# Dense expert gates built once for all first keys, half of them kept in DRAM, and one-hots without GpSimd

**Profiler page.** One profiled execution on the slowest core, in us unless ns is written; L12 is line 12 of the kernel. 1 busy time (PEld: TensorE's weight loads), 2 busy tenths in 40 slices (PEclk: granted clock), 3 DMA queues, 4 the chain that ended last, 5 costly groups with the idle time before them and its releaser, 6 DMA issues.

```text
span 3382.0 us, 30087 instructions
## 1 busy us (share of the span) xinstructions
PE 2753.0 (81%) x11262; PEld 2012.2 (59%) x11262; DVE 1795.9 (53%) x3124; ACT 880.4 (26%) x1876; POOL 1052.9 (31%) x504
## 2 busy tenths in 40 slices
PE   5988798799975697977935599939989697799777
PEld 3858687588865565644625543339844245688665
DVE  4756522338866667677677676660035442455212
ACT  2022222132233311111123311122145331334222
POOL 4713476311123222222233322243600105244241
PEclk9978799899975598988955599978969798899898
DMA  2210032138841199999952289923200102122221
GB/s 105 94 55 1 13 135 71 50 132 277 277 155 47 54 387 362 415 363 355 417 202 81 81 342 396 417 102 106 90 32 1 38 0 75 63 92 95 87 87 56
DMA packets 92384, 525.07 MB, mean 155 GB/s; under 512 B 10160, under 2 KB 10800, under 8 KB 47440
## 3 DMA queue, kind: packets, MB, share of 16 engines
q1 hardware_dynamic: 55376, 254.70, 20.6%
q0 software_dynamic: 36864, 268.45, 20.4%
HBM read 521.02 MB, written 2.10 MB: 155 GB/s over the span
## 4 chain that ended last, share of the span: by engine, by line
PE 56%; DVE 19%; DMA 17%; issue 5%; ACT 2%; POOL 1%; DVEq 0%; ACTq 0%; SPq 0%; POOLq 0%
PE psum L537 10%; PE psum L538 10%; PE psum L539 10%; DMA ring<-in_expert_uv,area 9%; PE psum L879 7%; DMA area<-in_expert_uv,area 6%; PE psum L894 5%; DVE H L1969 3%; DVE area L2000 2%; PE psum L1024 2%; PE psum L1013 2%; DMA ring<-in_expert_ut 2%; PE psum L1139 2%; DVE area L1985 1%; PE psum L1019 1%
## 5 line engine op out<-in xcount | busy, mean ns | idle before, releaser
L570 POOL TENSOR_TENSOR ring_rounded<-ring,ring_rounded 128x2048 fp32r<-128x2048 f32 (+3 forms) x97 | 436.1, 4496 | 319.0 <-ACT ring_rounded L576 314.7
L894 PE MATMUL psum<-XT,ring 128*128 128x256 f32 x2048 | 464.7, 385 | 81.4 <-ACT area L1396 73.1
L894 PEld LDWEIGHTS psum<-XT,ring 128*128 128x128 f32 x2048 | 390.6, 192 | 175.8 <-issue 114.3
L904 PE MATMUL psum<-ring,area 128*128 128x512 f32 x1024 | 468.6, 603 | 14.9 <-DMA ring<-in_expert_uv 11.1
L566 POOL TENSOR_TENSOR ring_rounded<-ring,vec 128x2048 fp32r<-128x2048 f32 x55 | 201.7, 3668 | 683.1 <-DMA ring<-in_stream 683.1
L879 PE MATMUL psum<-area 128*128 128x64 f32 x1024 | 233.4, 423 | 221.3 <-DVE area L2000 100.8
L538 PE MATMUL psum<-area_rounded,ring_rounded 128*128 128x512 f32 (+2 forms) x968 | 373.0, 385 | 0.0
L537 PE MATMUL psum<-XT_rounded,ring_rounded 128*128 128x512 f32 (+1 forms) x904 | 356.1, 394 | 10.6 <-DVE area_rounded L589 10.6
L2302 POOL DMA_INDIRECT ring<-in_expert_uv,area x154 | 153.6, 997 | 667.7 <-DVE H L1969 621.9
L879 PEld LDWEIGHTS psum<-area 128*128 128x128 f32 x1024 | 223.2, 331 | 231.8 <-issue 191.0
L539 PE MATMUL psum<-XT_rounded,ring_rounded 128*128 128x512 f32 (+1 forms) x904 | 353.9, 391 | 0.0
(11 more groups left out here) (376 smaller groups left out, 4094.5 us busy)
## 6 DMA issues: line engine op xcount, KB each, us to landing
ring<-in_stream SPq DMA_DIRECT2D x90, 1024.0 KB, 4.8
ring<-in_expert_ut SPq DMA_DIRECT2D x128, 512.0 KB, 7.3
ring<-in_expert_uv SPq DMA_DIRECT2D x128, 512.0 KB, 9.1
ring<-in_stream SPq DMA_DIRECT2D x4, 2048.0 KB, 8.0
ring<-in_stream SPq DMA_DIRECT2D x7, 512.0 KB, 3.4
ring<-in_expert_uv,area POOLq DMA_INDIRECT x154, 8.6
ring<-in_stream SPq DMA_DIRECT2D x3, 768.0 KB, 4.3
H<-in_x SPq DMA_DIRECT2D x1, 2048.0 KB, 7.9
```

What stands on the lines that cost most here:

```text
L570: pool.tensor_tensor(low, raw, high.bitcast(F32), ALU.subtract).then_inc(S("weights_split"), 1)
L894: ins = pe.matmul(bank[:, 0:TD], DU[:, i % DS, c, :], XD[:, c, :], start=(c == 0), stop=(c == KC - 1))
L904: ins = pe.matmul(psum[2 * b + k][:], GD[:, i % HALF_I, b * P:(b + 1) * P], DV[:, i % DS, k * 512:(k + 1) * 512], start=(i == 0), stop=(i ...
```

**Timings so far.**

| | before |
|---|---|
| median of 3 runs | 3383.74 us (3378.74 to 3391.78) |
| the profiled execution, its own time | 3383.86 us |
| its span | 3382.0 us |
| busy PE / DVE / ACT / POOL, share of the span | 81% / 53% / 26% / 31% |
| granted TensorE clock, mean | 0.864 |
| bytes read from DRAM | 521.02 MB |
| gates of the first half | 971 to 1173 us of the span |
| down tiles 0 to 63 with up tiles 64 to 127 | 1173 to 1739 us |
| gates of the second half | 1739 to 1950 us |
| down tiles 64 to 127 | 1950 to 2210 us |

**Computes.**

```python
def peer_ffn(xn, w_query, sub_keys, expert_u, expert_v):
    ...
    scores = jnp.einsum("bshpd,hpnd->bshpn", q, sub_keys)          # 8 heads, 2 key sets, 128 keys each
    s_top, i_top = lax.top_k(scores, 16)
    cand = s_top[..., 0, :, None] + s_top[..., 1, None, :]
    cand_idx = i_top[..., 0, :, None] * 128 + i_top[..., 1, None, :]
    ...
    best, pos = lax.top_k(cand, 16)
    idx = jnp.take_along_axis(cand_idx, pos, axis=-1)
    gates = jax.nn.softmax(best, axis=-1)
    ...
    u, v = expert_u[it], expert_v[it]                               # 128 experts of 1024 for each token
    act = jax.nn.gelu(jnp.einsum("td,ted->te", xt, u), approximate=False)
    return jnp.einsum("te,ted->td", gt * act, v)
```

**Change tried.** The gates of all 128 first keys are built in one pass of 32 groups, ahead of down tile 0: the one-hot of first keys is 128 wide, and a group's product fills two PSUM banks (4 to 7 in turn) in place of one. VectorE applies the first half of each product as before. ScalarE copies the second half to SBUF, and SyncE stores it to a DRAM tensor (32 stores of 256 KB). After up tile 127 the stored halves are read back into six buffers, and VectorE multiplies them into the activations from SBUF. The one-hots of second keys are made by VectorE for even groups (one comparison) and by ScalarE for odd groups (eight squares of 128 x 128 and the clipping), and none by GpSimd, which now only issues gathers, as far ahead as the five buffers allow. The plan has 16 sparse steps in the one build (8 before), none in the second place (16 before), and so 8 more beside the tiles. The one-hot of first keys has moved into two of the down tiles' buffers, so their first loads wait for the end of the build.

```diff
@@ -150,8 +150,9 @@
 PAIRS = ([("sparse", 0, 0)] + [("dense", b, 2 * n) for b in range(2) for n in range(PH // 2)]
          + [("sparse", 0, 2)] + [("sparse", 0, 4), ("sparse", 0, 6)] + [("sparse", 1, 2 * n) for n in range(PH // 2)])
 STEPS_START = 9 * PAIR_STEPS
-STEPS_FIRST = 8
-STEPS_SECOND = 16
+STEPS_FIRST = 16
+STEPS_SECOND = 0
+STORED = 6
 STEPS_TOTAL = NSP + 2
 
 
@@ -373,7 +374,8 @@
         DV = ring_flat[:, DS * D:2 * DS * D].rearrange("p (s d) -> p s d", s=DS)
         UV = [ring_flat[:, 6144 + 2048 * r:8192 + 2048 * r] for r in range(3)] + [region(2048, 2048), region(10240, 2048)]
         HOT_J = region(8192, 2, BANK_T, NKEY)
-        HOT_I = [region(29184, BANK_T, HALF_I), region(30720, BANK_T, HALF_I)]
+        HOT_I = ring_flat[:, 3072:5120].rearrange("p (s t i) -> p s t i", s=2, t=BANK_T)
+        KEPT = [region(29184, 512), region(30720, 512)] + [region(8192 + 512 * n, 512) for n in range(4)]
         IOTA = stats[:, 128:256]
         GD = region(12288, HALF_I, TD)
         IDX = region(28672, NSP).bitcast(U32)
@@ -481,6 +483,7 @@
         YP = region(10240, TB, D)
         FQ = region(14336, TB, D)
 
+        kept = nc.dram_tensor("kept_gates", (GROUPS, P, 512), F32).ap()
         block = ctx.enter_context(nc.Block())
 
         STAGE_ENGINES = 3
@@ -868,16 +871,17 @@
                     ins = pe.transpose(psum[6 + b][:, n * P:(n + 1) * P], DSEL[b][:, n, :], ident)
                 ins.then_inc(S("sel_turned"), 1)
 
-            def gates_build(half):
+            def gates_build():
+                pe.wait_ge(S("gelu_done"), HALF_I)
                 for g in range(GROUPS):
-                    bank, n = psum[6 + g % 2], GROUPS * half + g
-                    if n >= 2:
-                        pe.wait_ge(S("gates_applied"), n - 1)
-                    pe.wait_ge(S("hot_i"), n + 1)
-                    pe.wait_ge(S("hot_j"), n + 1)
+                    if g >= 2:
+                        pe.wait_ge(S("gates_applied"), g - 1)
+                    pe.wait_ge(S("hot_i"), g + 1)
+                    pe.wait_ge(S("hot_j_act" if g % 2 else "hot_j_dve"), g // 2 + 1)
                     for t in range(BANK_T):
-                        ins = pe.matmul(bank[:, t * HALF_I:(t + 1) * HALF_I], HOT_J[:, g % 2, t, :],
-                                        HOT_I[g % 2][:, t, :], start=True, stop=True)
+                        bank, at = psum[4 + 2 * (g % 2) + t // 4], t % 4 * NKEY
+                        ins = pe.matmul(bank[:, at:at + NKEY], HOT_J[:, g % 2, t, :], HOT_I[:, g % 2, t, :],
+                                        start=True, stop=True)
                     ins.then_inc(S("hot_used"), 1)
 
             def up_tile(i):
@@ -910,11 +914,10 @@
                     sel_transposes(0)
                 up_tile(i)
             sel_transposes(1)
-            gates_build(0)
+            gates_build()
             for i in range(HALF_I):
                 down_tile(i)
                 up_tile(HALF_I + i)
-            gates_build(1)
             for i in range(HALF_I, NKEY):
                 down_tile(i)
             stage_end(pe, 3)
@@ -1395,15 +1398,26 @@
                         bank = psum[i % 6]
                     act.activation(GD[:, i % HALF_I, :], bank[:, 0:TD], ACT.Gelu).then_inc(S("gelu_done"), 1)
 
-            def hots_act(half, every):
-                for g in range(GROUPS):
-                    n, hot = GROUPS * half + g, HOT_J[:, g % 2, :, :]
-                    act.wait_ge(S("key_apart"), n + 1)
-                    act.activation(hot, hot, ACT.Square).then_inc(S("apart_squared"), 1)
-                    act.wait_ge(S("apart_squared"), n + 1)
-                    act.activation(hot, hot, ACT.Relu, scale=-1.0, bias=V("ones", 0, 1)).then_inc(S("hot_j"), 1)
-                    if g % every == every - 1:
-                        sparse_act()
+            def hot_act(g):
+                hot = HOT_J[:, g % 2, :, :]
+                if g >= 2:
+                    act.wait_ge(S("hot_used"), g - 1)
+                for t in range(BANK_T):
+                    col = g * BANK_T + t
+                    act.activation(hot[:, t, :], IOTA, ACT.Square, scale=-1.0, bias=DSELT[:, 1, col:col + 1])\
+                       .then_inc(S("apart_squared"), 1)
+                act.wait_ge(S("apart_squared"), BANK_T * (g // 2 + 1))
+                act.activation(hot, hot, ACT.Relu, scale=-1.0, bias=V("ones", 0, 1)).then_inc(S("hot_j_act"), 1)
+
+            def gates_stage(g):
+                act.wait_ge(S("hot_used"), g + 1)
+                if g >= 2:
+                    act.wait_ge(S(f"gates_kept{g % 2}"), 16 * (g // 2))
+                for c in range(2):
+                    ins = act.activation(KEPT[g % 2][:, 256 * c:256 * (c + 1)].rearrange("p (t i) -> p t i", t=4),
+                                         psum[4 + 2 * (g % 2) + c][:].rearrange("p (t i) -> p t i", t=4)[:, :, HALF_I:],
+                                         ACT.Copy)
+                    ins.then_inc(S("stage_part") if c == 0 else S("gates_staged"), 1)
 
             pair_act(0)
             for n in range(1, 10):
@@ -1412,10 +1426,16 @@
                 pair_steps_act(n, range(7 * (n - 1), 7 * n))
             tiles_act([HALF_I - 1])
             sel_copy(1)
-            hots_act(0, GROUPS // STEPS_FIRST)
+            act.wait_ge(S("iota_landed"), 16)
+            for g in range(GROUPS):
+                if g % 2:
+                    hot_act(g)
+                if g:
+                    gates_stage(g - 1)
+                if g % 2:
+                    sparse_act()
+            gates_stage(GROUPS - 1)
             for i in range(NKEY):
-                if i == HALF_I:
-                    hots_act(1, GROUPS // STEPS_SECOND)
                 if i < HALF_I:
                     tiles_act([HALF_I + i])
                 if i in PAIR_AT:
@@ -1977,31 +1997,45 @@
                 if m >= 2:
                     sparse_add(m - 2)
 
-            def gates_apply(half, g):
-                dve.wait_ge(S("hot_used"), GROUPS * half + g + 1)
-                if g == 0:
-                    dve.wait_ge(S("gelu_done"), HALF_I * (half + 1))
+            def gates_apply(g):
+                dve.wait_ge(S("gates_staged"), g + 1)
+                for c in range(2):
+                    at = g * BANK_T + 4 * c
+                    ins = dve.tensor_tensor(GD[:, :, at:at + 4], GD[:, :, at:at + 4],
+                                            psum[4 + 2 * (g % 2) + c][:].rearrange("p (t i) -> p i t", t=4)[:, 0:HALF_I, :],
+                                            ALU.mult)
+                    if c:
+                        ins.then_inc(S("gates_applied"), 1)
+                    else:
+                        step(ins)
+
+            def gates():
+                for g in range(GROUPS):
+                    cols = slice(g * BANK_T, (g + 1) * BANK_T)
+                    hot = HOT_I[:, g % 2, :, :]
+                    iota = IOTA.unsqueeze(1).to_broadcast([P, BANK_T, NKEY])
+                    if g >= 2:
+                        dve.wait_ge(S("hot_used"), g - 1)
+                    step(dve.tensor_tensor(hot, iota, DSELT[:, 0, cols].unsqueeze(2).to_broadcast([P, BANK_T, NKEY]),
+                                           ALU.is_equal))
+                    if g % 2 == 0:
+                        dve.tensor_tensor(HOT_J[:, g % 2, :, :], iota,
+                                          DSELT[:, 1, cols].unsqueeze(2).to_broadcast([P, BANK_T, NKEY]),
+                                          ALU.is_equal).then_inc(S("hot_j_dve"), 1)
+                    settled()
+                    dve.tensor_tensor(hot, hot, DSELT[:, 2, cols].unsqueeze(2).to_broadcast([P, BANK_T, NKEY]),
+                                      ALU.mult).then_inc(S("hot_i"), 1)
+                    if g:
+                        gates_apply(g - 1)
+                    if g % 2:
+                        sparse_step()
+                gates_apply(GROUPS - 1)
+
+            def kept_apply(g):
+                dve.wait_ge(S(f"kept_landed{g % STORED}"), 16 * (g // STORED + 1))
                 aw = GD[:, :, g * BANK_T:(g + 1) * BANK_T]
-                dve.tensor_tensor(aw, aw, psum[6 + g % 2][:].rearrange("p (t i) -> p i t", t=BANK_T), ALU.mult)                   .then_inc(S("gates_applied"), 1)
-
-            def gates(half, every):
-                for g in range(GROUPS):
-                    n, cols = GROUPS * half + g, slice(g * BANK_T, (g + 1) * BANK_T)
-                    hot = HOT_I[g % 2]
-                    if n >= 2:
-                        dve.wait_ge(S("hot_used"), n - 1)
-                    step(dve.tensor_tensor(hot, IOTA[:, HALF_I * half:HALF_I * (half + 1)].unsqueeze(1)
-                                           .to_broadcast([P, BANK_T, HALF_I]),
-                                           DSELT[:, 0, cols].unsqueeze(2).to_broadcast([P, BANK_T, HALF_I]),
-                                           ALU.is_equal))
-                    if g:
```

(63 more changed lines are left out.)

**Outcome.** The kernel now needs 5.4% less time.

| | before | after |
|---|---|---|
| median, taken side by side | 3386.51 us (3378.74 to 3391.78) | 3202.59 us (3200.01 to 3209.59) |
| span of the profiled execution | 3382.0 us | 3197.9 us |
| granted TensorE clock, mean | 0.864 | 0.899 |
| bytes read / written in DRAM | 521.02 / 2.10 MB | 529.40 / 10.49 MB |

The ratio is 0.9462, 95% interval 0.9437 to 0.9487: 5.4% faster, or 184 us.

The account below looks back on a forecast made before the run. It took DMA to limit the two tile stages and nothing to be saturated in the gate builds. Terms -211 + 35 - 12 + 22 + 8 = -158 us gave 3226 us; with uncosted handoffs likeliest 3236 us, range 3200 to 3290 us.

Parts of the forecast that it names:

- The second build goes, about 35 us come in its place: Second gate build: its 211 us vanish; 32 multiplications of 0.69 us (22 us) fed by late loads, about 35 us in all.
- The one build takes 190 us: Single gate build: a pair of groups takes 11.8 us, the build 190 us, 12 less than 202.
- the mis-sized term of the sum: Single gate build: the -12 us in the sum, for a build of 190 us in place of 202.
- The premise that 16 passes of 128 columns cost what 16 of 64 columns cost: TensorE in the single build: a 128-column pass costs what a 64-column one does; condition for 11.8 us a pair.
- Sparse steps given back, early loads and late down tiles cost 22 + 8 us: DMA-bound tile stages: 8 sparse steps cost 22 us; six early loads and late first down tiles about 8 us more.
- the allowance of 10 us for handoffs: Single build: more handoffs than could be costed, so likeliest time 3236 us rather than the summed 3226 us.
- the 158 us: Whole kernel: the predicted net gain, -211 + 35 - 12 + 22 + 8 = -158 us.
- The way to a slower kernel: Build about 400 us (double-cost passes, contended VectorE), read-back about 90 us: 3490 us; chance of slower by over 0.5% 0.03.

**Why the prediction held, and where it was off.**

The main cause of the measured 184 us: the gates took 420 us on the path before (207.1 + 212.8) and take 210 us after (177.1 + 32.7). Cheaper groups are enough for most of that. With the one-hots taken off GpSimd and VectorE's multiplication put ahead of the application, and still two builds, the kernel took 3245.1 us where the kernel before took 3384.7 beside it; the single build with the stored half and its plan of sparse steps brought the remaining 43 us, to 3202.6.

- "The second build goes, about 35 us come in its place." The second build of 212.8 us (predicted as 211) gave way to 32.7 us. The size is right by luck: I had VectorE's 32 multiplications at 0.69 us each, 22 us, waiting for loads. They take 1.02 us each, since an operand from SBUF was priced like the one from PSUM, and VectorE waits 2.3 us in all. With the stores and loads left out the kernel took 3207.9 us (ratio to before 0.9476, interval 0.9442 to 0.9509, overlapping the 0.9462 of the whole change), so the round trip through DRAM is hidden: without it the DMA share falls from 0.39 to 0.28 in the build and from 0.80 to 0.17 in the read-back.
- "The one build takes 190 us." It takes 177. This was the mis-sized term of the sum: -12 us, where -30 were measured. 13 us of the miss are the build's own; 5 are its start, as the rows that it was reckoned from begin at 971 us and VectorE's first comparison at 966.6. A pair of groups costs 11.1 us and not 11.8: VectorE's operations follow each other every 1.14 us where I took 1.25, the four applications take 1.4 and not 1.6 us, and the sparse step 2.3 and not 2.5. The premise that 16 passes of 128 columns cost what 16 of 64 columns cost held: 3.77 us against 3.65 at the lower clock.
- "Sparse steps given back, early loads and late down tiles cost 22 + 8 us." The two tile stages became 19.0 and 10.5 us longer, together 29.5, at 374 and 377 GB/s, where they had run at 371 and 383. Length times rate gives about 11 MB more in them than before, 30 us at 375 GB/s: as an estimate, the eight steps (8.4 MB) and the six early loads (1.6 MB) are nearly all of these bytes. The first down tile began 4.7 us after the build (1149.5 against 1144.8), where it began 0.2 us after it before, since its load now waits for the build's end. With the stores and loads left out the stage with the six loads took no less time (586 against 583.0 us), so a price of these loads by themselves is not seen.
- The step that failed is the allowance of 10 us for handoffs "that I can't cost", which put the likeliest time at 3236 us: there was nothing to pay. The sum without it, 3226 us, is 23 us above the measured time, 18 of them the mis-sized build.
- The prediction shared the 158 us out wrongly, as nearly all for the build that goes and 12 us for the cheaper groups. That is one way of counting: what the second build cost depends on what a group costs. It never named the exchanged order of multiplication and application. That alone, in the kernel before, gave 3336.1 against 3384.7 us; GpSimd's part alone gave 3299.5 against 3380.9; both together gave 139.6 us. The 48.6 and 81.3 added are 129.9, and the times are not known well enough to tell these sums apart.
- The single build cannot be given one price, either. Undone one at a time in the kernel after, the parts cost 53 us (GpSimd makes the one-hots again, 3255.5), 31 us (old order, 3233.9) and 43 us (two builds, 3245.1), in sum 127 of the 184. With the new order, the single build is worth 81 us where GpSimd still makes the one-hots (3336.1 to 3255.5), and 43 where it does not. GpSimd's one-hots were seen to hurt in two ways. In the kernel before it held up VectorE's multiplication (2.1 in place of 0.7 us, between TensorE's groups). In the single build the multiplication was hardly held up (1.27 against 1.22 us), but TensorE waited 125 us for ScalarE at the end of the chain gather, subtraction, square and clip, and the build took 224.7 us.
- The way to a slower kernel (passes at double price, VectorE held up as before, loads one latency after another) did not come about in any of its three parts.

What stays open: no run took apart the 29.5 us that the tile stages grew by. One build with GpSimd's one-hots in the old order was not run, so it is not known what the single build by itself is worth in the kernel before. And every kernel without GpSimd's one-hots also had freer gathers. In the kernel with two builds and the old order the tile stages were as long with them as before (562.7 and 263.8 against 564.0 and 262.7 us), so they gave nothing there; inside the builds they were not tested apart.

**What to carry to other kernels.**

When two engines hand a buffer back and forth, look at the order of one engine's program first: what the other engine waits for should stand ahead of what waits for the other engine. Here that costs two exchanged statements and was worth 49 us in the kernel before and 31 us in the kernel after. And before a repeated stage is priced as gone, price it as cheap: the single build looked like 176 us (a build of 211 us for 35 us of late multiplications), and was worth 43 once the group itself was mended.

**What the runs showed of the hardware.**

- VectorE multiplies 512 elements for each partition in 0.69 us when the second operand comes from PSUM, read with a step of 64 elements. From SBUF, read with the same step, it takes 1.02 us, and 1.03 us with almost no DMA traffic beside it. The Trainium skill, SBUF — State Buffer, in the section "Door 1: The DMA port swizzle (why `[64,N]` ≈ `[32,N]`)", gives SBUF lines of 16 bytes and a penalty for each access that crosses to a new one. The 1.02 us fit that; no run here changed the step alone. Two operands from SBUF are not what costs the time: the multiplication of a one-hot, 512 elements with both operands from SBUF, took 0.69 us in the kernel with two builds and no one-hots by GpSimd.
- TensorE spent less time on the products in the build after (95.4 us, 128 columns a pass) than in either build before (116.7 us, 64 columns a pass). The granted clock in the build is 0.74 after, a mixture of the two levels of 1.2 and 2.4 GHz, and 0.51 and 0.50, the lower one, before. The timeline of the kernel after:

```profile
1037.59 5.44 PE L883 MATMUL psum<-ring,area 128*128 128x128 f32 x32 [5.16 <-DVE ring L2026]
```

  The engine had been idle for 5.2 us. The first 16 of these 32 passes took 3.60 us (up to 3.77 us in other pairs of groups), which leaves 1.84 us for the second 16. The granted clock went from the lower level to the upper one meanwhile:

```profile
1039.60:1040.60 1.00, 1.00 (x7) 1.00 (x7) 0.95 (x1) 0.00 (x0) 0.00 (x0) 0.50 0.22 90
1041.60:1042.60 1.00, 1.00 (x11) 1.00 (x11) 0.69 (x3) 0.28 (x2) 0.00 (x0) 1.00 0.00 0
```

  In the kernel with two builds, no one-hots by GpSimd and the new order, TensorE was busy 112 of 129 us in the first build with passes of 64 columns, 10.5 us at a stretch, and the clock stayed at 0.51. The runs do not show why the one clock rose and the other did not.
